# Up tiles of two feed-forwards as products of 512 columns, with work moved to VectorE and GpSimd

### Which function is being tuned?

```python
def causal_dwconv(x, w, b):
    y = b
    for k in range(k_width):
        y = y + w[k] * xp[:, k:k + s]
    return y

def conv_ffn(xn, up_w, conv_w, conv_b, down_w):
    h = causal_dwconv(xn @ up_w, conv_w, conv_b)     # 3 taps
    g, u = h[..., :D_FF], h[..., D_FF:]
    return (jax.nn.silu(g) * u) @ down_w
...
        h = rmsnorm(x, norm_ffn_g[i])
        x = x + conv_ffn(h, ffn_up_w[i], ffn_conv_w[i], ffn_conv_b[i], ffn_down_w[i])
```

### Which lines change?

From the eighth up tile of each feed-forward on, high and low input lie side by side, and the high weight takes both in one product of 512 columns (the halves of one bank); the low weight adds its product of 256 columns to the first half. VectorE sums the halves from the bank into an on-chip tile (`up_add`), and ScalarE and the taps read that tile. The product of gate and up tile and the low part of the down operand go from VectorE to GpSimd, for all 22 pairs of tiles; a low part stands behind the next product in GpSimd's list.

```diff
-        h_hi, h_lo = sb("h_hi", [P, KD * S], F32R), sb("h_lo", [P, KD * S], F32R)
+        h_parts = sb("h_parts", [P, 2 * KD * S], F32R)
+        h_hi, h_lo = h_parts[:, 0:KD * S], h_parts[:, KD * S:2 * KD * S]
...
+            def project_halves(u, bk, made=None):
+
+                for k in range(KD):
+                    wh, wl = hi_of(u)[:, k * P:(k + 1) * P], lo_of(u)[:, k * P:(k + 1) * P]
+                    if k == 0:
+                        pe.wait_ge(sem("whi"), u + 1)
...
+                    mm(bk[:, :], wh, h_parts.rearrange("p (c s) -> p c s", c=2)[:, :, k * S:(k + 1) * S], k == 0, False)
+                    if k == 0:
+                        pe.wait_ge(sem("wlo"), u + 1)
+                    last = mm(bk[:, 0:S], wl, tile(h_hi, k), False, k == KD - 1)
+                last.then_inc(sem("unit"), 1)
...
                 for m in range(3, 2 * FF_TILES):
-                    project([up(m)], [ring(("up", layer, m))[:, 0:S]], (n, True) if m == FIRST_UP else None, m == FIRST_UP - 1)
+                    if m < FIRST_UP:
+                        project([up(m)], [ring(("up", layer, m))[:, 0:S]], None, m == FIRST_UP - 1)
+                    else:
+                        project_halves(up(m), ring(("up", layer, m)), (n, True) if m == FIRST_UP else None)
...
-                        if m < FIRST_UP:
-                            act.wait_ge(*lay("ups", layer, m + 1))
-                        else:
-                            act.wait_ge(sem("unit"), u + 1)
+                        act.wait_ge(*lay("ups", layer, m + 1))
                         if m >= 6:
                             act.wait_ge(*lay("prod" if is_up else "gate", layer, i - 2))
-                        src = f_up[m] if m < FIRST_UP else bank[RING["up", layer, m][0]][:, 0:S]
-                        act.activation(f_acc[m % 6], src, ACT.Identity,
+                        act.activation(f_acc[m % 6], f_up[m % FIRST_UP], ACT.Identity,
...
+                def up_add(m):
+
+                    b = bank[RING["up", layer, m][0]]
+                    dve.wait_ge(sem("unit"), UNIT_OF[f"w_up{layer}", m] + 1)
+                    dve.wait_ge(*lay("fid", layer, m - FIRST_UP + 1))
+                    dve.tensor_reduce(f_up[m % FIRST_UP], b[:, :].rearrange("p (c s) -> p s c", c=2), AX.X, ALU.add).then_inc(sem("ups"), 1)
+
...
-                        b, acc = f_up[m] if m < FIRST_UP else bank[RING["up", layer, m][0]][:, 0:S], f_acc[m % 6]
+                        b, acc = f_up[m % FIRST_UP], f_acc[m % 6]
...
-                    if m >= 2 and not is_up:
-                        j = i - 1
-                        dve.wait_ge(*lay("gate", layer, j + 1))
-                        dve.wait_ge(*lay("ftap", layer, 2 * (2 * j + 2)))
-                        if j >= 3:
-                            dve.wait_ge(sem("glo"), g0 + j - 2)
-                        dve.tensor_tensor(f_prod[j % 3], f_gate[j % 2], f_acc[(2 * j + 1) % 6],
-                                          ALU.mult).then_inc(sem("prod"), 1)
-                    if m >= 3 and is_up:
-                        gu_split(g0 + (m - 3) // 2, f_prod[(m - 3) // 2 % 3])
...
+                    if FIRST_UP <= m + 1 < 2 * FF_TILES:
+                        up_add(m + 1)
...
+            def products(layer):
+
+                g0 = OPERAND0[f"ffn{layer}"]
+
+                def low(j):
+                    g = g0 + j
+                    pool.wait_ge(sem("ghi"), g + 1)
+                    pool.tensor_tensor(tile(g_lo, g % GU_SLOTS), f_prod[j % 3], tile(g_hi, g % GU_SLOTS).bitcast(F32),
+                                       ALU.subtract).then_inc(sem("glo"), 1)
+
+                for j in range(FF_TILES):
+                    pool.wait_ge(*lay("gate", layer, j + 1))
+                    pool.wait_ge(*lay("ftap", layer, 2 * (2 * j + 2)))
+                    if j >= 3:
+                        pool.wait_ge(sem("glo"), g0 + j - 2)
+                    pool.tensor_tensor(f_prod[j % 3], f_gate[j % 2], f_acc[(2 * j + 1) % 6], ALU.mult).then_inc(sem("prod"), 1)
+                    if j:
+                        low(j - 1)
+                low(FF_TILES - 1)
+
```

More of the change, by code:

```diff
@@ L289 @@
 OTHER_LOADS = other_loads()
-PER_LAYER = {"ups": FIRST_UP, "hfree": KD - 1, "xn": KD, "fid": 2 * FF_TILES, "ftap": 4 * FF_TILES, "gate": FF_TILES, "prod": FF_TILES, "c": 16, "cs": 1,
+PER_LAYER = {"ups": 2 * FF_TILES, "hfree": KD - 1, "xn": KD, "fid": 2 * FF_TILES, "ftap": 4 * FF_TILES, "gate": FF_TILES, "prod": FF_TILES, "c": 16, "cs": 1,
              "adas": ADA_STEPS, "adaf": 3, "kvA": 8, "kvD": 8, "cmpw": 48, "cmpm": 2, "gelu": 2, "com": 2, "co": 6,
@@ L344, in ffn @@
         for m in range(2 * FF_TILES):
-            yield (("up", layer, m), lay_count("ups", layer, m + 1) if m < FIRST_UP else lay_count("ftap", layer, 2 * (m + 1)),
+            yield (("up", layer, m), lay_count("ups", layer, m + 1),
                    m + 1 if 3 <= m < FIRST_UP else None)
@@ L652, in project @@
                             last.then_inc(sem("hfree"), 1)
+            def project_halves(u, bk, made=None):
[3 more added lines that the diff above has]
+                        pe.wait_ge(sem("whi"), u + 1)
+                    if made is not None:
+                        pe.wait_ge(sem("hhi"), operands(*made, k))
+                        pe.wait_ge(sem("hlo"), operands(*made, k))
+                    mm(bk[:, :], wh, h_parts.rearrange("p (c s) -> p c s", c=2)[:, :, k * S:(k + 1) * S], k == 0, False)
[3 more added lines that the diff above has]
+                last.then_inc(sem("unit"), 1)
             def project_rows(u, outs, width, one_bank=False):
@@ L2299, in gpsimd_program @@
             normed(N_FFN0)
+            products(0)
             square_adds(N_MIX1)
@@ L2303, in gpsimd_program @@
             normed(N_FFN1)
+            products(1)
             for n in (N_HYB0, N_HYB1):
```

### What does the profiler show before the change?

The page is one execution under the profiler, slowest core; times in us unless marked ns, Lnnn a source line. Parts: engine busy times, 40 slices in busy tenths (PEclk is TensorE's granted clock), DMA queues, the critical chain, the costliest instruction groups (busy, mean ns, idle before and its releaser), DMA issues.

```text
span 1164.2 us, 21387 instructions
## 1 busy us (share of the span) xinstructions
PE 1063.3 (91%) x8373; PEld 1000.0 (86%) x8373; DVE 850.1 (73%) x1745; ACT 682.1 (59%) x1329; POOL 70.7 (6%) x92
## 2 busy tenths in 40 slices
PE   4998988789899999978999999999799998899996
PEld 4998777589899999867889899999797888797885
DVE  6998655657998988675756998988747656747654
ACT  5667635536755556745656755555646674646672
POOL 0000101114000001110104000000000000000000
PEclk9999988889999999998989999999999999999998
DMA  8463212226587765422335687775333333433300
GB/s 310 146 217 146 93 60 101 73 94 234 198 298 278 259 252 181 148 107 74 108 112 204 244 318 273 278 258 185 122 133 109 110 110 150 145 109 132 104 21 37
DMA packets 51091, 190.02 MB, mean 163 GB/s; under 512 B 3888, under 2 KB 28720, under 8 KB 30128
## 3 DMA queue, kind: packets, MB, share of 16 engines
q1 hardware_dynamic: 50992, 188.66, 45.4%
HBM read 187.59 MB, written 1.05 MB: 162 GB/s over the span
## 4 chain that ended last, share of the span: by engine, by line
PE 66%; issue 16%; DVE 11%; ACT 5%; POOL 2%; DMA 0%; POOLq 0%; ACTq 0%; DVEq 0%
PE bank L624 65%; DVE w_lo L1619 3%; PE bank L1023 1%; ACT w_hi L1129 1%; DVE arena L1877 1%; POOL arena L2272 1%; POOL arena L2263 1%; ACT arena L1395 1%; DVE arena L2231 1%; DVE h_lo L1651 1%; DVE sq L1625 1%; DVE h_lo L1633 1%; ACT arena L1385 0%; ACT arena L1388 0%; DVE xT L2235 0%
## 5 line engine op out<-in xcount | busy, mean ns | idle before, releaser
L624 PE MATMUL bank<-h_hi,w_hi 128*128 128x256 f32 x1544 | 444.8, 288 | 11.9 <-ACT h_hi L1147 8.3
L624 PE MATMUL bank<-h_hi,w_lo 128*128 128x256 f32 x1544 | 438.4, 284 | 5.5 <-DVE w_lo L1619 5.5
L624 PE MATMUL bank<-h_lo,w_hi 128*128 128x256 f32 x1544 | 439.2, 284 | 1.1 <-DVE h_lo L1651 0.9
L1619 DVE TENSOR_TENSOR w_lo<-raw_sb,w_hi 128x1024 fp32r<-128x1024 f32 (+1 forms) x297 | 360.9, 1224 | 98.4 <-ACT w_hi L1129 97.4
L1129 ACT ACTIVATE w_hi<-raw_sb 128x1024 fp32r<-128x1024 f32 (+1 forms) x297 | 309.9, 1051 | 91.3 <-PE bank L624 91.1
L624 PEld LDWEIGHTS bank<-h_hi,w_hi 128*128 128x128 f32 x1544 | 295.7, 192 | 27.6 <-issue 19.5
L624 PEld LDWEIGHTS bank<-h_hi,w_lo 128*128 128x128 f32 x1544 | 295.5, 191 | 5.8 <-DVE w_lo L1619 5.8
L624 PEld LDWEIGHTS bank<-h_lo,w_hi 128*128 128x128 f32 x1544 | 295.3, 191 | 2.1 <-DVE h_lo L1651 1.3
L624 PE MATMUL bank<-g_hi,w_hi 128*128 128x256 f32 x672 | 198.5, 295 | 25.5 <-DVE g_lo L1672 13.3
L624 PE MATMUL bank<-g_hi,w_lo 128*128 128x256 f32 x672 | 195.8, 291 | 0.0
L624 PE MATMUL bank<-g_lo,w_hi 128*128 128x256 f32 x672 | 195.6, 291 | 0.0
(11 more groups left out here) (193 smaller groups left out, 1175.2 us busy)
## 6 DMA issues: line engine op xcount, KB each, us to landing
raw_sb<-w_up SPq DMA_DIRECT2D x44, 1024.0 KB, 4.9
arena<-w_ada SPq DMA_DIRECT2D x24, 1024.0 KB, 6.5
raw_sb<-w_down SPq DMA_DIRECT2D x22, 1024.0 KB, 4.8
raw_sb<-w_ssd_in SPq DMA_DIRECT2D x20, 1024.0 KB, 4.8
raw_sb<-w_qz SPq DMA_DIRECT2D x20, 1024.0 KB, 4.8
raw_sb<-w_ssd_out SPq DMA_DIRECT2D x8, 1024.0 KB, 4.8
raw_sb<-w_attn_in SPq DMA_DIRECT2D x8, 1024.0 KB, 4.7
raw_sb<-w_out SPq DMA_DIRECT2D x32, 256.0 KB, 3.5
```

Of the source, the lines that this page charges most:

```text
L624: return pe.matmul(out, lhsT, rhs, start=start, stop=stop, skip_group_check=True)
L1619: dve.tensor_tensor(lo_of(v), raw_of(v), hi_of(v).bitcast(F32), ALU.subtract).then_inc(sem("wlo"), 1)
```

### What were the times without the change?

| | us |
|---|---|
| median of 3 runs | 1165.55 |
| the profiled execution, its own time | 1165.48 |
| its span | 1164.2 |
| TensorE (PE) busy | 1063.3 (91%) |
| VectorE (DVE) busy | 850.1 (73%) |
| ScalarE (ACT) busy | 682.1 (59%) |
| GpSimd (POOL) busy | 70.7 (6%) |

### What was predicted before the run?

TensorE bounds the feed-forward before; after, VectorE at 4.33 to 4.57 us per tile (4.10 plus stretching) against 4.27 gives 4 to 22 us over 74 tiles, plus late low parts, less milder contention: likeliest 9 more, 1175 us, range 1158 to 1194.

### Did it help?

New time over old: 1.0259, so slower.

The changed kernel takes 1195.11 us (median of 4, 1191.81 to 1196.66) against 1164.08 us before (4 runs, 1161.93 to 1167.73): 2.6% slower, ratio 1.0259 with a 95% interval of 1.0221 to 1.0298. The profiled execution took 1193.68 us, its span is 1192.3 us.

What follows compares the result with a forecast made beforehand.

Steps and rivals of the forecast that it cites:

- VectorE takes the lead from TensorE: Feed-forward up tiles: VectorE would need 4.33 to 4.57 us per tile against TensorE's 4.27; slower by over 0.5%: chance 0.6.
- the stretching: VectorE's on-chip operations beside GpSimd's 1.87 us per pair of tiles: 0.23 to 0.47 us more per tile.
- milder contention: Allowance for GpSimd slowing VectorE less than estimated, taken off the 4 to 22 us; likeliest case 9 us more.
- The idle time: VectorE per up tile: works 3.83 us of TensorE's 4.27, so 0.43 us is free.
- The sum: VectorE's new sum over 512 elements per up tile: estimated at 0.60 us from 0.33 for 256 and 1.14 for 1024.
- the work handed over: Gate product and low part leaving VectorE, 0.33 us from start to start each: 0.33 us less per tile.
- TensorE's gain: Eight fewer products per up tile at 11.8 ns fixed cost: 0.09 us per tile, 7 us over 37 tiles in two layers.
- the outcome in which TensorE still leads: Contention nearly nil in the feed-forwards, the 7 us come through: about 1159 us; faster by over 0.5%: chance 0.2.
- a later last low part: End of each layer's feed-forward: the last low part comes later, costing 1 to 2 us per layer.

### Why the prediction had the side right and the size wrong

The prediction said: slower by about 9 us to 1175 us (1158 to 1194), because VectorE takes the lead from TensorE. Measured were 1164.1 us before and 1195.1 us after, 31 us slower, just outside the range.

**The main cause.** VectorE becomes the engine that leads the feed-forwards, by two additions that its idle time can't both hold. Over the two feed-forwards its busy time goes from 345.4 to 396.2 us. Of the 50.8 us, 13.9 are work (the sums, less the gate products and low parts handed over) and 37.0 are stretching while GpSimd runs: with GpSimd's operations cut to 8 of 256 columns, and everything else of the change in place, VectorE was busy for 359.3 us and the kernel took 1164.0 us, the time of before. VectorE's idle time could give only 24.7 us (43.8 to 19.1). The remaining 26.1 us are the longer feed-forwards; of the 31 us by the medians, 2 lie elsewhere in the profiled execution and 3 are the difference between profiled executions and medians. With VectorE relieved elsewhere, by narrowing an unrelated vector product, the whole change took 1164.3 us, so VectorE's total sets the loss and not the place of the handed-over steps. Taken one at a time, the sum cost 13.5 us (1178.0 us) and the handover 4.9 (1169.4 us); together they cost 31, since VectorE's idle time can take up only one of the two additions.

**The step that failed: the stretching, in its size.** The prediction took GpSimd's operations to stretch VectorE by 0.23 to 0.47 us per tile, 17 to 35 us over 74 tiles, and for its 9 us a value at the low end, expecting milder contention. It measured 37.0 us, above that range: 0.42 for each of the 88 operations on GpSimd. That they are the cause is shown apart from the rest: two operations per pair of tiles that nobody waits for, put on GpSimd beside the sum alone, made VectorE 27.6 us busier and the kernel 24 us slower. With the handover alone, and no sum, VectorE's busy time was 348.3 us against 345.4: the work that was taken from it came back as stretching, and the kernel was 0.45% slower (0.28 to 0.62).

**The idle time: mis-sized too.** The prediction let all of the 0.43 us that VectorE had free per tile, 32 us, go before TensorE had to wait. Between the eighth tile's first product and the last up tile VectorE was idle for 29.1 us before and for 6.1 after; over the whole feed-forwards 24.7 us went. With work 14 + stretching 37 - idle 25 the sum is 26 us; the prediction's form of it, 20 + (17 to 35) - 32, gave some 4 to 22.

**The sum and the work handed over: right in size.** The sum was put at 0.60 us from start to start; the trace has 0.60 (405.53 - 404.93). With the sum alone VectorE was busy for 39.5 us more, 0.53 for each of 74. The handed-over work was booked for 74 tiles at 0.33 us and is for all 88 (29 us from start to start, 25.6 by VectorE's busy time), so the net work is 13.9 us where the prediction's terms gave 0.27 x 74 = 20. This error went the other way and hid 6 us of the miss in the stretching.

**TensorE's gain: half right, and of no use.** The prediction took 11.8 ns per product as a fixed cost, the difference between 118.5 ns and 256 columns at 2.4 GHz, and booked 7 us as saved by eight products fewer per tile. It used this only for the outcome in which TensorE still leads (1159 us), not for its 9 us. A k-step took 0.356 us before (three products of 256 columns) and 0.349 us after (one of 512 and one of 256), at a granted clock of 1.00 in both: 6.6 ns saved, 3.9 us in all. So part of the 11.8 ns goes with the product and the rest grows with the columns. With GpSimd's operations cut to 8 columns, where VectorE had room, the kernel still took 1164.0 us: the gain of 3.9 us did not come through. The Trainium skill, in "TensorE: Matmul & The Clock Gate", section "Wait — 56ns, not 53.3ns?", gives N ÷ 2.4 GHz and about 2.5 ns for back-to-back products; by it a product of 256 columns would be 109 ns and one of 512 216 ns, an estimate from that page of the Trainium skill. The trace disagrees on both (118 and 230 ns).

**What was not a cause, and what stays open.** TensorE waited 20.2 us for GpSimd's low parts, which looks like a cause by itself. In the kernel with VectorE relieved it is 8.9 us with GpSimd's list unchanged, and the loss is gone, so more than half of those waits passed on VectorE's lateness. The prediction also charged 1 to 2 us per layer for a later last low part: from the last up product to the last down product it took 11.4 us per layer before and with the handover alone, so this term is nil there. Putting each low part before the next gate product saved 16 us by the medians (1179.1 us), 8.7 us in the feed-forwards of the profiled executions, 7.3 of which are less busy time of VectorE. It meets other operations of VectorE; how much of the 16 us is that and how much is earlier low parts was not separated. Nor was what the lower granted clock (0.91) adds where TensorE waits at the end of a layer, at most 2 us per layer.

**How an operation is stretched.** GpSimd's low part started while VectorE's vector product of two on-chip operands ran, ended 0.6 us after it, and VectorE's next operation took 1.74 us instead of 1.22; the sum, which reads a bank, kept its 0.68 us. The Trainium skill, in "SBUF — State Buffer", section "SBUF: two separate sides", states that an operation of GpSimd that reads SBUF (the on-chip memory) and one of VectorE with two SBUF inputs exclude each other for the whole instruction. The trace agrees in that both engines lengthen: GpSimd's low part took 1.71 us against 0.80 in the mean where it stood before the next product, and VectorE's operation 0.52 us more. The place of the operands decides it: with the handover alone, 24 taps that read one operand from a bank took 470 to 482 ns beside GpSimd, as without it, and 10 taps with both on chip took 826 to 944 ns instead of 491.

### What carries over to other kernels?

Moving elementwise work from a nearly full VectorE to GpSimd was no relief here, where most of VectorE's time goes to operations with two on-chip operands: price every GpSimd operation at what it takes from VectorE. That was 0.42 us in the whole change and 0.31 with operations that nobody waits for, against 0.33 us that such an operation costs VectorE itself. An operation that reads a bank was not stretched, so which operations GpSimd's will meet matters as much as how many there are.

Before a fixed cost per product is booked as a gain, measure both widths over a whole block of products: here fusing two products of 256 columns into one of 512 saved 7 ns, not the 11.8 ns that a division had given, and a handful of k-steps would have shown none of it. A gain of an engine that does not lead, or whose work is bounded at the ends of a layer by another, need not reach the time.

And when an engine at 90% gains work, ask where its idle time lies: of VectorE's 43.8 us, 12 lay ahead of the eighth up tiles, where the sums do not fall, and 16 to 19 were left in every kernel that VectorE led. The loss may show late: more than half of it stood behind the last up tile.

### What did the runs show of the hardware beyond what was expected?

- From start to start a product of these operands takes 0.118 us for 256 columns and 0.230 us for 512 (medians), at a granted clock of 1.00. An up tile has 16 loads of weights instead of 24, and its time falls by 0.05 us (2.85 to 2.80).
- GpSimd's operation of 256 columns takes 0.74 us when it meets the sum from a bank and up to 1.73 us when it meets an operation of VectorE on 1024 on-chip elements, which then itself takes about 0.5 us more.
- The same tap of VectorE beside a running GpSimd operation takes 0.47 to 0.48 us if one of its operands comes from a bank, and 0.83 to 0.94 us if both are on chip.
- GpSimd's operations on 8 columns left VectorE's times as they were (weights' low part 1225 ns in the mean against 1223 before), though there were just as many of them.
